# GpSimd takes more of the branch blocks' splits in a mixer kernel, and TensorE multiplies a sixth block ahead of the weights

## The chip, the cores and the metric

The kernel runs on all 8 cores of one Trainium2 chip. Every core works on its own 128 of the 1024 tokens (and on all of them where keys and values are concerned), and no core waits for another. The metric is the device time in microseconds (us) of the slowest core.

## The reference, cut to what matters

One encoder layer: a half-step SwiGLU network, a token mixer, a second half-step SwiGLU network, and a gated per-layer input. The change lies in the mixer:

```python
def token_mixer(u, w_in, ...):
    z = u @ w_in
    aq, ak, av, mq, mk, mv, mo, mg, bg = split_cols(z, IN_SIZES)
    ...
    ya = windowed_gqa(aq, ak, av, attn_sink) @ w_branch_attn
    mqk = silu(centred_depthwise_conv(concatenate([mq, mk], -1), conv_w, conv_b))   # 5 taps
    ...
    gates = (mg + b_gates)                    # input and forget gates of the mLSTM
    hm = mlstm_bidirectional(mq, mk, mv, li_fw, lf_fw, li_bw, lf_bw)
    ...
    hm = hm * sigmoid(mo)
    ym = hm @ w_branch_mlstm
    merged = sigmoid(bg[..., :D_MODEL]) * ya + sigmoid(bg[..., D_MODEL:]) * ym
    return merged @ w_out
```

## The kernel before, in words

All matrices are fp32. Each weight block (128 rows by 1024 numbers, `w_raw`) is split into a high part `w_hi` and a rest `w_lo`, so that three fast products (lines 462 to 464: high by high, high by low, low by high) give nearly the full precision. ScalarE writes `w_hi` (`split_hi`, line 444). VectorE writes `w_lo` (`split_lo`, line 448), or GpSimd does (`split_lo_pool`, line 453) for the blocks listed in `POOL_LO_SIG`. There are four places for split blocks (`SPLIT`), so ScalarE may split block b only when TensorE has consumed block b-4, and five raw places at this point, so SyncE's queue loads block b when block b-5 is split.

Blocks have numbers: `B_MK + h` are the key weights of the four mLSTM heads, and `B_SIG + 0` to `B_SIG + 23` the output gate and the branch gates (six groups of four; below they are called branch blocks 0 to 23). `sig_pe(pe, m)` multiplies branch block m: six matmuls of 512 columns. `splits(b)` in the program of ScalarE or VectorE means: do all splits up to block b that are still due on this engine.

Around the change the engines' programs are written out by hand, and semaphores alone tie them together.

TensorE: keys of head 3 (`B_MK + 3`), then branch blocks 0 to 4, then `weights_pe`. This makes nine arguments of the mLSTM weights (v = 0 to 8, lines 1719 to 1722), in two PSUM halves, so that v waits until ScalarE has taken the exponential of v-2. Before v = 0 it waits for all steps of the gate rows (`row_dve` 21, the last of which is line 1699), for the ScalarE copies at lines 1685 to 1690, and for the convolution of head 2. Branch blocks are put in between (`between`): 5 after v = 6, and 6 and 7 after v = 8. Then `scores_pe` (lines 1747 and 1753) needs the silu of all four heads' keys, and after it comes attention.

VectorE: the gate rows' steps up to line 1676 (`row_dve` 19), the convolution of head 2 (`convolve_keys(dve, 2)`: four edge operations, then four taps, each with a long operation on PSUM and SBUF and a short one on two SBUF tiles, line 1591), with the splits of branch blocks 3 and 4 after its third and fourth tap, then the rests of the gate rows (lines 1697 and 1699), the convolution of head 3, and the split of branch block 6.

ScalarE: high part of branch block 2, then `gates_parts_act` (five copies, lines 1685 to 1690, from `row_dve` 19 on), the high parts of 3 and 4, `keys_left` of head 3 (line 1562, for which the convolution of head 3 waits), the high part of 5, silu of head 2's keys, and then the nine exponentials (line 1732) with the high parts of 6 and 7 between them, a table load and the silu of head 3's keys (line 1567).

GpSimd: the splits of branch blocks 0 to 2, the transfer of `window` once TensorE is through with the keys (line 2572), a wait for `row_dve` 21, the splits of 5 and 7, a wait for all nine weights' arguments, and the later splits (9, 11, ...).

Of the kernel before, what the change touches and what calls it, by code (L numbers as in the profile page):

```python
# [88 lines left out]
B_SIG = B_MK + MH  # L89
N_SIG = 6  # L90
B_UT = B_SIG + 4 * N_SIG
# [11 lines left out]
SPLIT = 4  # L103

POOL_LO_NORM = ()
POOL_LO_SIG = tuple(B_SIG + n for n in (0, 1, 2)) + tuple(range(B_SIG + 5, B_UT + SPLIT, 2))
POOL_LO_MERGE = ()
POOL_LO = POOL_LO_NORM + POOL_LO_SIG + POOL_LO_MERGE
RAW, RAW_MORE, RAW_LAST = 5, 8, 2
# [71 lines left out]
def build(nc, t, out):  # L181
    with ExitStack() as ctx:
# [299 lines left out]
        def sems(text):  # L482
# [24 lines left out]
        bias_zero, gate_zeroed, row_act, row_dve, key_left, pad_done, conv_step, keys_ready = sems(  # L507
            "bias_zero gate_zeroed row_act row_dve key_left pad_done conv_step keys_ready")
# [1057 lines left out]
            act.wait_ge(conv_step, KEY_STEPS * (h + 1))  # L1566
            nc.scalar.activation(keys[:, h, :, :], keys[:, h, :, :], ACT.Silu).then_inc(keys_ready, 1)

        def convolve_keys(dve, h, between=lambda n: None):
            dve.wait_ge(key_left, h + 1)  # L1570
            acc = key_acc(h)
            first, last = slice(0, PAD), slice(P - PAD, P)
            if h:
                dve.wait_ge(conv_step, KEY_STEPS * h)

            nc.vector.tensor_tensor(edges[:, 1:NB, 0, :], acc[:, 0:NB - 1, last], pads[:, 1:NB, 0, :], ALU.mult)
            nc.vector.tensor_tensor(edges[:, 0, 0, :], acc[:, NB - 1, last], pads[:, 0, 0, :], ALU.mult)
            nc.vector.tensor_tensor(edges[:, 0:NB - 1, 1, :], acc[:, 1:NB, first], pads[:, 0:NB - 1, 1, :], ALU.mult)
            nc.vector.tensor_tensor(edges[:, NB - 1, 1, :], acc[:, 0, first], pads[:, NB - 1, 1, :], ALU.mult
                                    ).then_inc(pad_done, 1)  # L1580
            dve.wait_ge(pad_done, h + 1)
            for n, k in enumerate(k for k in range(TAPS) if k != PAD):
                if n:
                    dve.wait_ge(conv_step, KEY_STEPS * h + 2 * n)
                far = k - PAD
                if far < 0:
                    parts = [(slice(-far, P), acc[:, :, 0:P + far]), (slice(0, -far), edges[:, :, 0, PAD + far:PAD])]
                else:
                    parts = [(slice(0, P - far), acc[:, :, far:P]), (slice(P - far, P), edges[:, :, 1, 0:far])]
                for cols, src in parts:  # L1590
                    nc.vector.scalar_tensor_tensor(out=keys[:, h, :, cols], in0=src, scalar=tap(k, MH + h),  # L1591
                                                   in1=keys[:, h, :, cols], op0=ALU.mult, op1=ALU.add
                                                   ).then_inc(conv_step, 1)
                between(n)

# [81 lines left out]

        ROW_STEPS = 19  # L1680

        def gates_parts_act(act):

            act.wait_ge(row_dve, ROW_STEPS)
            nc.scalar.activation(gm_hi[:, :, :], row_a[:, :].rearrange("p (b n) -> p b n", n=P), ACT.Copy
                                 ).then_inc(row_act, 1)
            nc.scalar.activation(spread_hi[:, :, :], spread[:, :, :], ACT.Copy).then_inc(row_act, 1)
            nc.scalar.activation(sel_r[:, :, :], sel_in[:, :, :], ACT.Copy).then_inc(row_act, 1)
            nc.scalar.activation(heads_r[:, :, :], heads_in[:, :, :], ACT.Copy).then_inc(row_act, 1)
            nc.scalar.activation(order_r[:, :, :], order_in[:, :, :], ACT.Copy).then_inc(row_act, 1)  # L1690

        def own_max_exp(act):
            nc.scalar.activation(OWN_EM, OWN_EM, ACT.Exp).then_inc(row_act, 1)
# [840 lines left out]
        @block.gpsimd  # L2534
        def _(pool):
            nc.gpsimd.memset(ident[:, :], 0.0).then_inc(ident_zero, 1)
            pool.wait_ge(ident_zero, 1)
            nc.gpsimd.affine_select(out=ident[:, :], in_=ident[:, :], compare_op=ALU.not_equal, fill=1.0, base=0,
                                    pattern=[[-1, P]], channel_multiplier=1).then_inc(ident_ready, 1)
            nc.gpsimd.memset(eps[:, 0:1], EPS).then_inc(eps_ready, 1)  # L2540
            nc.gpsimd.memset(eps[:, 1:2], 4.0 * EPS).then_inc(eps_ready, 1)
            nc.gpsimd.memset(ones[:, :], 1.0).then_inc(eps_ready, 1)
            nc.gpsimd.memset(gate_bias[:, :], 0.0).then_inc(bias_zero, 1)

            start_pool(pool)
            pool.dma_start(sinks[:, :], t["attn_sink"].to_broadcast([P, AH])).then_inc(small_in, 16)
            pool.wait_ge(bias_zero, 1)
            by_head = t["b_gates"].rearrange("a (w g h) -> w (a h) g", w=2, g=2)
            for way in range(2):
                pool.dma_start(gate_bias[32 * way:32 * way + MH, :], by_head[way], allow_slow_non_contiguous=True  # L2550
                               ).then_inc(small_in, 16)
            pool.dma_start(pads[:, :, :, :].rearrange("p b s n -> p (b s n)"), table("pads")).then_inc(small_in, 16)
            pool.dma_start(rope[:, :, :, :].rearrange("p b s n -> p (b s n)"), table("rope")).then_inc(small_in, 16)
            for g in range(GROUPS):
                hidden_pool(pool, g)
            pool.dma_start(gain_a[:, :], row("ffn1_norm_post")).then_inc(gains_in, 16)
            pool.dma_start(gain_b[:, :], row("mix_norm_pre")).then_inc(gains_in, 16)
            mix_norm_pool(pool)

            pool.wait_ge(u_made, NB)  # L2560
            pool.dma_start(sel_in[:, :, :].rearrange("p b n -> p (b n)"), table("sel")).then_inc(tables_in, 16)
            pool.dma_start(heads_in[:, :, :].rearrange("p b n -> p (b n)"), table("heads")).then_inc(tables_in, 16)
            pool.dma_start(order_in[:, :, :].rearrange("p b n -> p (b n)"), table("order")).then_inc(tables_in, 16)
            pool.wait_ge(spilled, 16 * NB)
            pool.dma_start(den_sel[:, :, :].rearrange("p b n -> p (b n)"), table("den")).then_inc(tables_in, 16)
            convolve_queries(pool)
            own_columns(pool)
            for b in POOL_LO_SIG[:3]:
                split_lo_pool(pool, b)

            pool.wait_ge(*consumed(B_MK + MH - 1))
            pool.dma_start(window[:, :], table("window")).then_inc(window_in, 16)
            pool.wait_ge(row_dve, ROW_STEPS + 2)
            for b in POOL_LO_SIG[3:5]:
                split_lo_pool(pool, b)
            pool.wait_ge(arg_done, VB)
            pool.dma_start(mlstm_gain[:, :], row("mlstm_norm")).then_inc(mgain_in, 16)
            for b in POOL_LO_SIG[5:]:
                split_lo_pool(pool, b)
            pool.wait_ge(mgain_in, 16)  # L2580
            pool.wait_ge(sig_done, 1)
            gated = sig[:, 0:2, :].rearrange("p n m -> p (n m)")
            nc.gpsimd.tensor_tensor(gated, gated, mlstm_gain[:, :], ALU.mult).then_inc(gs_ready, 1)
            pool.wait_ge(gs_ready, 1)
            pool.dma_start(p_in[:, :], t["p"][:, :]).then_inc(p_loaded, 16)

            pool.wait_ge(ot_done, 1)
            for n, name in enumerate(("mix_norm_post", "ffn2_norm_pre", "ffn2_norm_post", "ple_norm_pre",
                                      "ple_norm_post")):
                pool.dma_start(gains[n][:, :], row(name)).then_inc(own_gains, 16)  # L2590

            pool.wait_ge(own_gains, 16 * 5)
            own_gains_pool(pool)
            for b in POOL_LO_MERGE:
                split_lo_pool(pool, b)
# [50 lines left out]
        def _(act):  # L2646
# [6 lines left out]
            splits = splitter(hi, act, 2)  # L2653
# [34 lines left out]
            splits(B_SIG + 1)  # L2688
            key_silu(act, 1)
            keys_left(act, 2)  # L2690
            splits(B_SIG + 2)
            gates_parts_act(act)
            splits(B_SIG + 4)
            keys_left(act, 3)
            splits(B_SIG + 5)
            key_silu(act, 2)
# [62 lines left out]
        def _(dve):  # L2759
# [6 lines left out]
            splits = splitter(lo, dve, 2, POOL_LO)  # L2766
# [42 lines left out]
            gates_dve_c(dve)  # L2809
            assert row_steps[0] == ROW_STEPS  # L2810
            splits(B_SIG + 2)
            convolve_keys(dve, 2, lambda n: splits(B_SIG + 1 + n) if n in (2, 3) else None)
            gates_parts_dve(dve)
            convolve_keys(dve, 3)
            splits(B_SIG + 6)
# [58 lines left out]
        def _(pe):  # L2874
            ffn1_pe(pe)
            project_pe(pe)
            for m in range(5):
                sig_pe(pe, m)

            def between(v):  # L2880
                for m in {6: (5,), 8: (6, 7)}.get(v, ()):
                    sig_pe(pe, m)
            weights_pe(pe, between)
            scores_pe(pe)
# [88 lines left out]
```

## Time and profile before

| what | us |
|---|---|
| median of the 3 runs shown (lowest, highest) | 1136.15 (1075.12, 1178.97) |
| time of the profiled execution | 1064.58 |
| its span on the slowest core, core 7 | 1062.7 |
| spans of the eight cores | 1053.3 to 1062.7 |
| TensorE, VectorE, ScalarE, GpSimd busy in the span | 1024.4, 794.8, 548.2, 192.7 |

The span runs from the first to the last instruction of a core; the time has 1.9 us more around it. All times of the trace are counted from the span's start on core 7. A busy time counts instructions that an engine has in hand, also while they are held up.

### The profile page before, as it was taken

What the parts mean: (1) busy time and instruction counts of PE and PEld (TensorE: products, weight loads), DVE (VectorE), ACT (ScalarE), POOL (GpSimd) and SP (SyncE); (2) the same over time, 40 slices, a digit from 0 to 9 for tenths busy, and PEclk for the clock granted to TensorE, in tenths of its full rate; (3) what the DMA queues carried; (4) which work ended last, traced back from release to release, by engine and by line L of the source; (5) the groups of instructions that cost most, each with busy time, mean ns of one, the idle gap of its engine ahead of it and who ended that gap; (6) DMA issues with size and microseconds to landing.
All of it is one profiled execution on the core that took longest, in us unless ns stands there. A gap on an engine that the chain in (4) does not pass through costs nothing.

```text
span 1062.7 us, 13544 instructions; the slowest of 8 cores (1053.3 to 1062.7 us)
## 1 busy us (share of the span) xinstructions
PE 1024.4 (96%) x4785; PEld 845.0 (80%) x4785; DVE 794.8 (75%) x1071; ACT 548.2 (52%) x851; POOL 192.7 (18%) x168
## 2 busy tenths in 40 slices
PE   6889999999999999999999999999989999999996
PEld 4678888888888888887888888898767789778875
DVE  6867667766766766665778888895976945989987
ACT  6543333333333333344444475664384754788776
POOL 3602202212221220220000000026233423000000
PEclk9999999999999999999999999999989999999999
DMA  7024343423423424489886665785134579999993
GB/s 219 16 77 126 92 99 110 115 75 109 136 73 108 121 87 107 133 241 266 275 257 221 192 208 152 222 231 178 47 119 149 169 218 304 326 322 319 325 311 115
DMA packets 128036, 185.10 MB, mean 174 GB/s; under 512 B 8827, under 2 KB 65201, under 8 KB 127970
## 3 DMA queue, kind: packets, MB, share of 16 engines
q1 hardware_dynamic: 119522, 153.98, 49.0%
q0 software_dynamic: 8448, 30.27, 8.6%
q8 instruction: 38, 0.62, 0.2%
q14 instruction: 28, 0.23, 0.1%
HBM read 159.31 MB, written 24.90 MB: 173 GB/s over the span
## 4 chain that ended last, share of the span: by engine, by line
PE 77%; DVE 11%; DMA 6%; ACT 3%; issue 2%; SPq 0%; DVEq 0%; ACTq 0%
PE acc L462 24%; PE acc L464 24%; PE acc L463 24%; DMA w_raw<-ffn_w 3%; DVE w_lo L448 3%; DVE keys L1591 2%; DMA down_raw<-ffn_w 2%; DVE item_lo L889 1%; ACT w_hi L444 1%; PE acc L1753 1%; PE acc L1747 1%; PE acc L2289 1%; DMA x_in<-x 1%; PE acc L779 1%; DMA w_raw<-w_in 1%
## 5 line engine op out<-in xcount | busy, mean ns | idle before, releaser
L448 DVE TENSOR_TENSOR w_lo<-w_raw,w_hi 128x1024 fp32r<-128x1024 f32 x135 | 170.4, 1287 | 39.3 <-ACT w_hi L444 37.7
L444 ACT ACTIVATE w_hi<-w_raw 128x1024 fp32r<-128x1024 f32 x150 | 156.3, 1057 | 63.0 <-PE acc L464 45.7
L462 PE MATMUL acc<-S_hi,item_hi 128*128 128x512 f32 x352 | 137.4, 390 | 2.7 <-ACT p_c L1020 2.7
L464 PE MATMUL acc<-S_hi,item_lo 128*128 128x512 f32 x352 | 137.0, 389 | 0.0
L463 PE MATMUL acc<-S_lo,item_hi 128*128 128x512 f32 x352 | 136.9, 389 | 0.0
L462 PE MATMUL acc<-item_hi 128*128 128x512 f32 x308 | 121.0, 393 | 2.4 <-DVE item_lo L889 2.4
L889 DVE TENSOR_TENSOR item_lo<-item_f,item_hi 128x512 fp32r<-128x512 f32 x88 | 76.5, 870 | 59.7 <-ACT item_hi L874 59.7
L464 PE MATMUL acc<-item_hi,item_lo 128*128 128x512 f32 x308 | 120.6, 391 | 0.0
L463 PE MATMUL acc<-item_lo,item_hi 128*128 128x512 f32 x308 | 120.4, 391 | 0.0
L874 ACT ACTIVATE item_hi<-down_raw 128x512 fp32r<-128x512 f32 x110 | 67.0, 626 | 76.1 <-PE acc L464 65.9
L462 PE MATMUL acc<-A_hi,item_hi 128*128 128x512 f32 x264 | 103.9, 393 | 0.8 <-DVE A_lo L700 0.7
L464 PE MATMUL acc<-A_hi,item_lo 128*128 128x512 f32 x264 | 103.7, 393 | 0.0
L463 PE MATMUL acc<-A_lo,item_hi 128*128 128x512 f32 x264 | 103.7, 393 | 0.0
L889 DVE TENSOR_TENSOR item_lo<-down_raw,item_hi 128x512 fp32r<-128x512 f32 x110 | 78.3, 729 | 28.9 <-ACT item_hi L874 28.1
L462 PEld LDWEIGHTS acc<-S_hi,item_hi 128*128 128x128 f32 x352 | 66.1, 188 | 16.8 <-issue 3.1
L889 DVE TENSOR_TENSOR item_lo<-quarter,item_hi 128x512 fp32r<-128x512 f32 x66 | 60.5, 916 | 24.7 <-ACT item_hi L874 24.7
L464 PEld LDWEIGHTS acc<-S_hi,item_lo 128*128 128x128 f32 x352 | 66.1, 188 | 13.8
L463 PEld LDWEIGHTS acc<-S_lo,item_hi 128*128 128x128 f32 x352 | 66.1, 188 | 13.6
L462 PEld LDWEIGHTS acc<-item_hi 128*128 128x128 f32 x308 | 58.2, 189 | 15.0 <-DVE item_lo L889 2.9
L874 ACT ACTIVATE item_hi<-item_f 128x512 fp32r<-128x512 f32 x88 | 55.5, 631 | 25.7 <-DVE item_f L910 18.1
L874 ACT ACTIVATE item_hi<-quarter 128x512 fp32r<-128x512 f32 x66 | 41.3, 629 | 51.5 <-PE acc L464 50.4
L464 PEld LDWEIGHTS acc<-item_hi,item_lo 128*128 128x128 f32 x308 | 58.1, 189 | 12.2
(367 smaller groups left out, 2107.8 us busy)
## 6 DMA issues: line engine op xcount, KB each, us to landing
w_raw<-ffn_w SPq DMA_DIRECT2D x66, 512.0 KB, 13.5
w_raw<-w_in SPq DMA_DIRECT2D x46, 512.0 KB, 5.3
quarter<-ffn_w SPq DMA_DIRECT2D x88, 256.0 KB, 4.8
down_raw<-ffn_w SPq DMA_DIRECT2D x88, 256.0 KB, 5.6
down_raw<-hid_dram SPq DMA_DIRECT2D x77, 256.0 KB, 4.6
hid_dram<-hid_sum POOLq DMA_DIRECT2D x11, 1024.0 KB, 6.5
hid_dram<-hid_f POOLq DMA_DIRECT2D x11, 512.0 KB, 3.4
x_in<-x SPq DMA_DIRECT2D x8, 512.0 KB, 9.7
```

The costliest lines, as they stand in the source:

```text
L444: nc.scalar.activation(w_hi[:, b % SPLIT, :], w_raw[raw_slot(b)][:, :], ACT.Copy).then_inc(whi_ready, 1)
L448: nc.vector.tensor_tensor(w_lo[:, b % SPLIT, :], w_raw[raw_slot(b)][:, :], w_hi[:, b % SPLIT, :].bitcast(F32), ALU.subtract).then_inc(wlo_ ...
L462: nc.tensor.matmul(acc, a_hi, b_hi, start=first, stop=False, skip_group_check=more)
L463: nc.tensor.matmul(acc, a_hi, b_lo, start=False, stop=False, skip_group_check=more)
L464: return nc.tensor.matmul(acc, a_lo, b_hi, start=False, stop=last, skip_group_check=more)
L779: mm = nc.tensor.transpose(turn_place(i)[:, k * P:(k + 1) * P], turn_source(x, b)[:, k * P:(k + 1) * P], ident[:, :])
L874: nc.scalar.activation(item_hi[:, m % SLOTS, :], item_source(m), ACT.Copy).then_inc(f1_hi, 1)
L889: nc.vector.tensor_tensor(item_lo[:, m % SLOTS, :], item_source(m), item_hi[:, m % SLOTS, :].bitcast(F32), ALU.subtract).then_inc(f1_lo, 1)
L1591: nc.vector.scalar_tensor_tensor(out=keys[:, h, :, cols], in0=src, scalar=tap(k, MH + h), in1=keys[:, h, :, cols], op0=ALU.mult, op1=ALU.a ...
L1747: mm = nc.tensor.matmul(bank(VB + b)[:, h * P:(h + 1) * P], keys[:, h, b, :], q_feat[:, h, :], start=True, stop=True)
L1753: mm = nc.tensor.matmul(DEN, den_sel[:, v, MH - 1 - h:MH - 1 - h + ROWS], weighed[:, v, h * P:(h + 1) * P], start=(v == 0 and h == 0), sto ...
L2289: return nc.tensor.matmul(late[3][:, cols], src[:, cols], by[:, :], start=first and k % 4 == 0, stop=not first and k % 4 == 3)
```

## The change

`POOL_LO_SIG` gains branch blocks 3 and 4, whose low parts GpSimd now makes instead of VectorE. GpSimd no longer waits for `row_dve` 21 before its next splits, which are 3, 4, 5 and 7; so 5 moves up too. VectorE's convolution of head 2 has no splits between its taps. ScalarE makes the high part of 3 ahead of the gate rows' copies, that of 4 after the second of the copies, and that of 5 after the last, ahead of `keys_left` of head 3. TensorE multiplies branch block 5 before the weights, 6 after v = 7, and 7 after v = 8.

```diff
-POOL_LO_SIG = tuple(B_SIG + n for n in (0, 1, 2)) + tuple(range(B_SIG + 5, B_UT + SPLIT, 2))
+POOL_LO_SIG = tuple(B_SIG + n for n in (0, 1, 2, 3, 4)) + tuple(range(B_SIG + 5, B_UT + SPLIT, 2))
...
-        def convolve_keys(dve, h, between=lambda n: None):
+        def convolve_keys(dve, h):
...
-                between(n)
...
-        def gates_parts_act(act):
+        def gates_parts_act(act, splits):
...
             nc.scalar.activation(spread_hi[:, :, :], spread[:, :, :], ACT.Copy).then_inc(row_act, 1)
+            splits(B_SIG + 4)
...
             nc.scalar.activation(order_r[:, :, :], order_in[:, :, :], ACT.Copy).then_inc(row_act, 1)
+            splits(B_SIG + 5)
...
-            pool.wait_ge(row_dve, ROW_STEPS + 2)
-            for b in POOL_LO_SIG[3:5]:
+            for b in POOL_LO_SIG[3:7]:
...
-            for b in POOL_LO_SIG[5:]:
+            for b in POOL_LO_SIG[7:]:
...
-            splits(B_SIG + 2)
-            gates_parts_act(act)
-            splits(B_SIG + 4)
+            splits(B_SIG + 3)
+            gates_parts_act(act, splits)
...
-            convolve_keys(dve, 2, lambda n: splits(B_SIG + 1 + n) if n in (2, 3) else None)
+            convolve_keys(dve, 2)
...
-            for m in range(5):
+            for m in range(6):
                 sig_pe(pe, m)
 
             def between(v):
-                for m in {6: (5,), 8: (6, 7)}.get(v, ()):
+                for m in {7: (6,), 8: (7,)}.get(v, ()):
```

## Rows read from the trace of the kernel before

**Rows 1.** Chain that ended last on the page, share by engine.

```profile
PE 77%; DVE 11%; DMA 6%; ACT 3%; issue 2%; SPq 0%; DVEq 0%; ACTq 0%
```

**Rows 2.** Busy time by stretch: start, length, busy (instructions) per engine, clock, DMA, GB/s.

```profile
core 7: us, PE busy (x) PEld busy (x) DVE busy (x) ACT busy (x) POOL busy (x), PEclk, DMA share, GB/s
...
774.10:780.00 5.90, 5.87 (x14) 4.50 (x15) 5.80 (x10) 4.13 (x5) 1.40 (x1) 0.50 0.61 178
780.00:790.60 10.60, 9.82 (x39) 6.40 (x38) 6.40 (x9) 9.43 (x14) 3.87 (x3) 1.00 0.40 106
...
880.00:920.00 40.00, 39.68 (x225) 34.11 (x224) 30.47 (x35) 26.95 (x38) 7.58 (x3) 1.00 0.99 317
```

**Rows 3.** Timeline of TensorE: start, length, line, tile, [idle before <- releaser].

```profile
774.13 0.80 PE L462 MATMUL acc<-w_hi,own_hi 128*128 128x512 f32 x1 [4.63 <-DVE w_lo L448]
...
779.41 0.63 PE L1719 MATMUL acc<-heads_r,gm_r 128*128 128x512 f32 x1
...
790.56 1.95 PE L1747 MATMUL acc<-q_feat,keys 128*128 128x128 f32 x16
```

**Rows 4.** Timeline of VectorE, same columns.

```profile
757.72 3.31 DVE L1656 TENSOR_TENSOR row_d<-row_c,row_a 64x1024 f32<-64x1024 f32 x1
...
767.48 0.68 DVE L1676 SCALAR_TENSOR_TENSOR spread<-heads_in,own_rows 64x512 f32<-64x512 f32 x1
...
768.62 1.27 DVE L1591 SCALAR_TENSOR_TENSOR keys<-acc,vecs,keys 128x1008 f32<-128x1008 f32 x1
769.80 0.23 DVE L1591 SCALAR_TENSOR_TENSOR keys<-edges,vecs,keys 128x16 f32<-128x16 f32 x1
...
772.85 1.22 DVE L448 TENSOR_TENSOR w_lo<-w_raw,w_hi 128x1024 fp32r<-128x1024 f32 x1
...
775.31 1.22 DVE L448 TENSOR_TENSOR w_lo<-w_raw,w_hi 128x1024 fp32r<-128x1024 f32 x1
776.56 1.35 DVE L1697 TENSOR_TENSOR gm_r<-row_a,gm_r 64x1152 fp32r<-64x1152 f32 x1
777.84 0.68 DVE L1699 TENSOR_TENSOR spread_r<-spread,spread_r 64x512 fp32r<-64x512 f32 x1
...
780.15 0.87 DVE L1591 SCALAR_TENSOR_TENSOR keys<-edges,vecs,keys 128x16 f32<-128x16 f32 x1
...
785.28 1.22 DVE L448 TENSOR_TENSOR w_lo<-w_raw,w_hi 128x1024 fp32r<-128x1024 f32 x1
```

**Rows 5.** Timeline of ScalarE, same columns.

```profile
768.20 1.17 ACT L1685 ACTIVATE gm_r<-row_a 64x1152 fp32r<-64x1152 f32 x1 [10.94 <-DVE spread L1676]
...
769.79 1.15 ACT L1688 ACTIVATE sel_r<-sel_in 128x1152 fp32r<-128x1152 f32 x1
...
771.67 1.99 ACT L444 ACTIVATE w_hi<-w_raw 128x1024 fp32r<-128x1024 f32 x2
...
785.45 1.09 ACT L444 ACTIVATE w_hi<-w_raw 128x1024 fp32r<-128x1024 f32 x1
...
787.27 1.17 ACT L1732 ACTIVATE weighed<-acc 128x512 f32<-128x512 f32 x2 [0.25 <-PE acc L1720]
788.46 1.28 ACT L1567 ACT_TABLE_LOAD   x1
789.75 1.06 ACT L1567 ACTIVATE keys<-keys 128x1024 f32<-128x1024 f32 x1
```

**Rows 6.** Timeline of GpSimd, same columns.

```profile
757.34 2.61 POOL L453 TENSOR_TENSOR w_lo<-w_raw,w_hi 128x1024 fp32r<-128x1024 f32 x1 [6.14 <-ACT w_hi L444]
765.72 0.59 POOL L2572 DMA_DIRECT2D window<-tables  x1 [5.77 <-PE acc L464]
778.61 2.38 POOL L453 TENSOR_TENSOR w_lo<-w_raw,w_hi 128x1024 fp32r<-128x1024 f32 x1 [12.29 <-DVE spread_r L1699]
786.62 2.39 POOL L453 TENSOR_TENSOR w_lo<-w_raw,w_hi 128x1024 fp32r<-128x1024 f32 x1 [5.63 <-ACT w_hi L444]
```

**Rows 7.** Waits of SyncE's queue from 700 us on: total, times, longest.

```profile
SPq L407 <- DVE o_sb L1938: 14.6, 1, 14.6
```

## The prediction

> **What bounds the kernel now.** I began with the chain that ended last. TensorE holds 77% of it and VectorE 11% [rows 1], so a change is worth what it does to TensorE's order of work, and the places where VectorE stands in the chain are those where TensorE waits for it. The busy times by stretch and TensorE's timeline show one such place in the part that is edited. From 769.50 to 774.13 us TensorE does nothing: branch block 3 waits 4.63 us for its low part from VectorE [rows 3]. Behind that gap the granted clock is 0.50, the lower of the two levels, until 780 [rows 2]. So blocks 3 and 4 take 774.13 to 779.41, 2.64 us each; at the higher level, half of that, 1.3. Then the weights start, at 779.41, and the scores at 790.56 [rows 3].
>
> VectorE's timeline says why block 3 is late: its split stands behind three taps of head 2's convolution, at 772.85. It also shows what the weights wait for: line 1699 ends at 777.84 + 0.68 = 778.52 [rows 4]. So the weights could have begun 0.89 us before TensorE was free for them. After that ScalarE leads: nine exponentials end at 788.44, then a table load and the silu of head 3's keys, until 790.81 [rows 5]. From the weights' start to there are 11.4 us.
>
> From 880 to 920 the DMA engines are busy 0.99 of the time at 317 GB/s [rows 2], but the queue's loads for that part waited 14.6 us for attention's output [rows 7]. A delay ahead of attention thus moves the tail as well. I count it in full.
>
> **How the time is counted.** The profiled execution took 1064.58 us, 1.9 around a span of 1062.7. The sum goes on that. The three runs shown are 1075.12, 1136.15 and 1178.97: the median is 71.6 us above the profiled execution, for the same program.
>
> **The change part by part.** *Removed from VectorE:* two splits. The first takes 772.85 to about 773.99 (1.14), the second 775.31 to 776.56 (1.25): **-2.4** [rows 4].
>
> *Added to GpSimd:* the same splits at 2.39 us each [rows 6], and block 5's, moved ahead of line 1697. GpSimd has nothing else to do then; after the `window` transfer (765.72 + 0.59) it stood idle 12.29 us until 778.61 [rows 6]. Taken alone, that is free. But GpSimd and VectorE get in each other's way. GpSimd's split of 757.34 lasts to 759.95; VectorE's line 1656, begun at 757.72, reads two SBUF tiles and lasts to 761.03, 3.31 us, of which it needs some 1.1 [rows 4, 6]. The short tap of 780.15 takes 0.87 in place of 0.23, and ends when GpSimd's split of 778.61 does (780.99) [rows 4, 6]. The long taps, which read PSUM, run through at 1.27. So a VectorE operation on two SBUF tiles, begun during a split, waits for the split's end.
>
> The Trainium skill states this as a rule that speaks against the change ("SBUF — State Buffer", section "SBUF: two separate sides"): the two engines share one pair of ports, held for a whole instruction, and the loser blocks entirely. By that rule alone, with each of the three splits costing VectorE its full length, the sum on the gate rows would be 3 x 2.39 - 2.4 = +4.8 us. The rows agree on the blocking, but VectorE loses only what is left of a split when it comes to such an operation.
>
> *Where the three splits fall.* Block 3: its high part needs TensorE's end with the keys, which releases GpSimd's `window` transfer at 765.72 [rows 6]; ScalarE takes about 1.0 [rows 5], and GpSimd asks at some 766.6. VectorE is then in the operation ahead of line 1676 and lets go just before 767.48 [rows 4]. GpSimd gets the ports, until 769.85. Line 1676 ends near 770.4 and not at 768.16: **+2.2**. ScalarE's gate copies wait for it; before, they began at 768.20, now at 770.4.
>
> Block 4: its high part comes after two copies (1.59, from 768.20 to 769.79 [rows 5]), at 772.0 to 773.05; GpSimd's split lasts from 773.1 to 775.5. A tap pair takes 1.41 (three between 768.62 and 772.85), with the short one 1.18 after the long one [rows 4]. The second short tap would start at 773.45 and waits to 775.5: **+1.9**.
>
> Block 5: three more copies (1.88, from 769.79 to 771.67 [rows 5]), its high part to 775.9, GpSimd's split from 775.95 to 778.35. The third short tap would start at 776.8: **+1.4**.
>
> In all 2.2 + 1.9 + 1.4 - 2.4 = **+3.1** on VectorE: line 1697 starts at 779.7 and not 776.56, line 1699 ends at 781.65 and not 778.52.
>
> *TensorE.* Block 3 starts at 769.9 behind block 2, and the gap of 4.63 goes. But block 4 waits for GpSimd until 775.5, 4.3 us after block 3 ends at 771.2: the gap has only moved. At the lower clock it ends at 778.1; block 5 (split by 778.35) takes until 781.0. The weights wait for VectorE until 781.7: **+2.3** against 779.41. What block 5 costs ahead of the weights is hidden by that wait; without the wait it would cost up to 2.64.
>
> *From the weights to the scores.* Block 5's 1.3 us between arguments 6 and 7 goes. But block 6 now stands ahead of argument 8, and its low part is VectorE's, behind head 3's convolution. That begins at 781.7 and takes 6.1 (from 778.54 to 785.28, less 0.64 of blocking [rows 4]), to 787.8; the split ends at 789.0. Block 6 takes until 790.4, argument 8 some 0.6 more, the last exponential 0.6 (two in 1.17), table load and silu 1.28 + 1.06 [rows 5], until 793.9. Before, this was 790.81: **+3.1**. Block 7's high part is there 7.1 us after the weights' start (786.54 before [rows 5]), so at 788.8; GpSimd gets the ports behind block 6's split and is done at 791.4, TensorE at 792.8, so the scores start at 792.8 with three heads and wait 1.1 us for the fourth. Part of the wait is won back, since two groups of scores are then nearly ready: I take **+2.6**.
>
> `keys_left` of head 3 comes about 2.7 us later behind block 5's high part, to about 777.1; head 3's convolution begins at 781.7 only, so this costs nothing (without that cover it would be those 2.7). SyncE's loads follow earlier splits of 3 to 5 and a later one of 6; their data is wanted only after the scores, which hides it.
>
> Sum: 1064.58 + 2.6 = 1067.2, **1067 us**. Bounds of the unknown: if VectorE slips line 1676 in ahead of GpSimd, 2.2 falls away and block 3 meets the first short tap instead (0.7 at least), about +1; if all three splits block in full, +4.8, with 0.8 for block 6. The likeliest case's own range is 1065 to 1071.
>
> **The rivals.** *Faster: GpSimd's splits pass beside VectorE.* The place is the short taps and line 1676; it decides if these do not wait. Then line 1699 ends at 778.52 - 2.4 = 776.1, block 5 is split by 776.1 and multiplied by 778.7 at the lower clock: weights 0.7 earlier, 1063.9. With the higher clock throughout they start at 777.4, 1062.6; more than the whole gap of 4.63 can't be won, 1060. Against it stand the two blocked operations [rows 4, 6]; for it, that a few tenths in ScalarE's order move a split off a short tap.
>
> *The delay is swallowed.* If the tail's transfers are the limit and begin on something that does not move, the time stays 1064.6. For it: DMA at 0.99 [rows 2]. Against it: the loads start with attention's output [rows 7].
>
> *Dearer: the clock.* TensorE has a gap of 4.3 us and then two short ones, so the lower clock may last through the weights. Blocks 6 and 7 then take 1.3 more each and the first argument 0.4: about +3.0 more, 1070. If the first two groups of scores (1.95 us [rows 3]) ran at that level too, as much again: 1072. Against it: the clock was back at 780, 5.9 us after TensorE resumed [rows 2].
>
> **How the numbers follow.** Forecast 0.60, faster 0.10, swallowed 0.15, dearer 0.15. All lie between 1060 and 1072, within 2% of before (21 us), which is about what a measurement of this kernel can tell from no change. Hence faster 0.02, same 0.95, slower 0.03, the outer ones for the spread of runs. That spread is also what the range must hold: a measured time may be that of an execution like the profiled one or one like the median shown, and nothing in this change decides which. The range goes from the best case that can be argued, 1060, to 1136.15 plus the 4.8 of full blocking, 1141; the highest run shown is left out.
>
> **What would show it.** In the changed kernel's trace: line 1676, or one short tap of head 2, above 2 us for each of GpSimd's splits of 3, 4 and 5; line 1699 ending 2 to 4 us later against the end of the keys; TensorE's gap ahead of block 4 instead of 3, and a new one ahead of the weights; block 6 waiting for VectorE ahead of argument 8. I am wrong if line 1699 ends earlier than before, or if the scores start later and the end does not.

## The result, and the profile after

Over 20 runs each, the changed kernel took 1076.48 us (median; 1073.27 to 1172.36) and the kernel before 1072.24 (1069.26 to 1193.35). Both lists hold a few executions in which the cores of a die ran at a lower clock (1094 us and above here), and the ratio leaves these out: **1.0037, 95% interval 1.0026 to 1.0049**. That is 4.0 us slower (2.8 to 5.3), and well within 2%. The profiled execution of the changed kernel took 1078.22 us, its slowest core, core 3, 1076.3. The clock of its eight cores was 0.986 to 0.993.

All marks below are counted from the start of the `window` transfer, the moment at which TensorE is through with the keys: 765.72 in the trace before [rows 6] and 766.41 in the one after. In the changed file the lines are moved by a few: line 1676 is 1675, 1697 is 1698, 1699 is 1700, and the scores are 1748 and 1754.

VectorE's timeline on core 3 of the changed kernel, columns as in [rows 4]:

```profile
768.20 2.77 DVE L1675 SCALAR_TENSOR_TENSOR spread<-heads_in,own_rows 64x512 f32<-64x512 f32 x1
...
772.61 0.23 DVE L1591 SCALAR_TENSOR_TENSOR keys<-edges,vecs,keys 128x16 f32<-128x16 f32 x1
772.87 1.28 DVE L1591 SCALAR_TENSOR_TENSOR keys<-acc,vecs,keys 128x1016 f32<-128x1016 f32 x1
774.06 2.03 DVE L1591 SCALAR_TENSOR_TENSOR keys<-edges,vecs,keys 128x8 f32<-128x8 f32 x1
776.12 1.28 DVE L1591 SCALAR_TENSOR_TENSOR keys<-acc,vecs,keys 128x1016 f32<-128x1016 f32 x1
777.31 1.62 DVE L1591 SCALAR_TENSOR_TENSOR keys<-edges,vecs,keys 128x8 f32<-128x8 f32 x1
...
781.69 0.68 DVE L1700 TENSOR_TENSOR spread_r<-spread,spread_r 64x512 fp32r<-64x512 f32 x1
...
788.50 1.22 DVE L448 TENSOR_TENSOR w_lo<-w_raw,w_hi 128x1024 fp32r<-128x1024 f32 x1
795.47 1.89 DVE L1766 SCALAR_TENSOR_TENSOR weighed<-acc,weighed 128x512 f32<-128x512 f32 x3 [5.75 <-PE acc L1748]
```

GpSimd's timeline of the same stretch:

```profile
767.36 3.06 POOL L453 TENSOR_TENSOR w_lo<-w_raw,w_hi 128x1024 fp32r<-128x1024 f32 x1 [0.35 <-ACT w_hi L444]
773.71 2.35 POOL L453 TENSOR_TENSOR w_lo<-w_raw,w_hi 128x1024 fp32r<-128x1024 f32 x1 [3.29 <-ACT w_hi L444]
776.53 2.37 POOL L453 TENSOR_TENSOR w_lo<-w_raw,w_hi 128x1024 fp32r<-128x1024 f32 x1 [0.48 <-ACT w_hi L444]
```

Read the two against each other. GpSimd's first split ends at 770.42, and line 1675, which had taken 0.68 us, takes 2.77. The second ends at 776.06, and the short tap of 774.06 takes 2.03 in place of 0.23. The third ends at 778.90, and the short tap of 777.31 takes 1.62. The long taps between them, which read PSUM, take their 1.28 with a split under way beside them. The gate rows' last rest ends at 782.37, mark 15.96; before it was 12.80 [rows 4].

TensorE's timeline on the same core, with the idle time before each instruction:

```profile
770.47 0.50 PE L462 MATMUL acc<-w_hi,own_hi 128*128 128x512 f32 x1 [0.28 <-POOL w_lo L453]
...
776.20 0.76 PE L462 MATMUL acc<-w_hi,own_hi 128*128 128x512 f32 x1 [4.08 <-DVE keys L1591]
...
782.42 0.50 PE L1720 MATMUL acc<-heads_r,gm_r 128*128 128x512 f32 x1 [0.81 <-DVE spread_r L1700]
...
789.77 0.50 PE L462 MATMUL acc<-w_hi,own_hi 128*128 128x512 f32 x1 [0.60 <-DVE w_lo L448]
...
793.52 0.83 PE L1748 MATMUL acc<-q_feat,keys 128*128 128x128 f32 x6
794.94 1.38 PE L1748 MATMUL acc<-q_feat,keys 128*128 128x128 f32 x10 [0.59 <-ACT keys L1567]
```

Block 3 now follows block 2 after 0.28 us. The gap of 4.63 [rows 3] has gone one block further: 4.08 ahead of block 4. (Its releaser is named as a VectorE tap; the split it needs, GpSimd's second, ends at 776.06, just ahead.) Then come 0.81 ahead of the weights, 0.60 at block 6 for VectorE's split, and 0.59 at the fourth head's keys. Busy time and clock by stretch (columns as in [rows 2]):

```profile
776.00:781.20 5.20, 5.00 (x11) 3.66 (x12) 5.10 (x6) 2.33 (x3) 2.42 (x2) 0.50 0.56 152
781.20:794.00 12.80, 10.20 (x39) 5.97 (x38) 8.35 (x15) 10.52 (x17) 3.11 (x2) 1.00 0.26 74
```

Blocks 4 and 5 run at the lower clock, the weights at the higher one again. And the waits of SyncE's queue from 700 us on:

```profile
SPq L407 <- DVE o_sb L1939: 14.9, 1, 14.9
```

The tail's loads still start with attention's output (14.6 us of waiting before, [rows 7]). That output comes from these VectorE operations, on core 7 before and on core 3 after; its mark is the end of the second one, 88.34 and 91.75:

```profile
853.30 0.76 DVE L1938 TENSOR_TENSOR o_sb<-acc,att 128x256 f32<-128x256 f32 x2
857.40 0.76 DVE L1939 TENSOR_TENSOR o_sb<-acc,att 128x256 f32<-128x256 f32 x2
```

### The profile page after: what moved, and what is told of

Its sections match the earlier page's. It is cut to its first block, busy times and chain, and to the rows that moved or that the text cites. A ratio compares the mean times of both kernels' runs of the same rounds, so it can differ in the third digit from the quotient of the medians.

```text
span 1076.3 us, 13543 instructions; the slowest of 8 cores (1056.7 to 1076.3 us)
## 1 busy us (share of the span) xinstructions
PE 1028.7 (96%) x4785; PEld 842.9 (78%) x4785; DVE 801.9 (75%) x1069; ACT 548.1 (51%) x851; POOL 199.1 (19%) x170
## 4 chain that ended last, share of the span: by engine, by line
PE 66%; DVE 14%; DMA 11%; ACT 4%; issue 3%; SPq 0%; DVEq 0%; ACTq 0%
PE acc L462 21%; PE acc L464 21%; PE acc L463 21%; DMA w_raw<-ffn_w 5%; DVE w_lo L448 3%; DVE keys L1591 3%; DMA down_raw<-ffn_w 2%; ACT w_hi L444 2%; DMA w_raw<-w_out 2%; DVE item_lo L889 1%; DMA quarter<-ffn_w 1%; PE acc L1754 1%; PE acc L1748 1%; PE acc L2290 1%; DMA w_raw<-u_dram 1%
## 5 line engine op out<-in xcount | busy, mean ns | idle before, releaser
L464 PEld LDWEIGHTS acc<-S_hi,item_lo 128*128 128x128 f32 x352 | 66.4, 189 | 13.9
L463 PEld LDWEIGHTS acc<-S_lo,item_hi 128*128 128x128 f32 x352 | 66.5, 189 | 13.7
L464 PEld LDWEIGHTS acc<-item_hi,item_lo 128*128 128x128 f32 x308 | 58.1, 189 | 12.2
```

Of the source, the lines that this page charges most:

```text
L463: nc.tensor.matmul(acc, a_hi, b_lo, start=False, stop=False, skip_group_check=more)
L464: return nc.tensor.matmul(acc, a_lo, b_hi, start=False, stop=last, skip_group_check=more)
```

## The experiments

*Theories.* **Ports:** VectorE loses what is left of a GpSimd split whenever it comes to an operation on two SBUF tiles. **Order:** TensorE's new order makes the scores late. **Tail:** what happens here does not reach the end as it is; the transfers behind attention decide.

The marks are those of the slowest core of each profiled execution; the ratio is to the kernel before, run on the same chip in turn, with its 95% interval. The experiments ran on three chips, on which the kernel before had medians of 1065.69, 1065.41 and 1065.02 us.

| kernel | line 1676 ends | last rest ends | weights start | first score product | ratio |
|---|---|---|---|---|---|
| before (core 7) | 2.4 | 12.8 | 13.7 | 25.9 | 1 |
| changed (core 3) | 4.6 | 16.0 | 16.0 | 29.1 | 1.0037 (1.0026 to 1.0049) |
| changed, once more (core 0) | 4.6 | 16.0 | 16.0 | 29.1 | 1.0032 (1.0018 to 1.0046) |
| short splits (core 4) | 2.4 | 10.7 | 10.7 | 23.8 | 0.9987 (0.9978 to 0.9997) |
| wait for line 1676 (core 3) | 2.5 | 13.9 | 13.9 | 27.0 | 1.0008 (0.9995 to 1.0022) |
| TensorE's old order (core 2) | 4.5 | 15.9 | 16.0 | 29.4 | 1.0021 (1.0008 to 1.0034) |
| before, with pure delay (core 5) | 2.5 | 15.6 | 15.6 | 28.5 | 1.0034 (1.0023 to 1.0044) |
| quarters (core 3) | 2.9 | 12.2 | 15.6 | 28.0 | 1.0016 (1.0003 to 1.0030) |
| changed, long taps first (core 1) | 0.4 | 11.2 | 11.3 | 24.8 | 0.9998 (0.9985 to 1.0010) |
| long taps first, two waits (core 2) | 0.4 | 9.2 | 9.2 | 21.9 | **0.9972 (0.9960 to 0.9985)** |
| before, long taps first (core 4) | 0.4 | 11.3 | 11.7 | 24.1 | 0.9991 (0.9981 to 1.0001) |
| quarters, old order (core 2) | 1.0 | 10.4 | 10.5 | 23.0 | 0.9992 (0.9982 to 1.0002) |

In every kernel with the old tap order two to four cores have line 1676 at 1.0 and all marks about 1.4 earlier (in the changed kernel's two profiles 2 and 4 of 8 cores). There GpSimd comes too late for line 1676; the changed kernel's last rest then ends at 12.4, and 11.4 before. The last row is such a core; its others stand at 2.9, 12.2 and 24.5.

**Short splits.** The three splits do 16 of 1024 columns.

```diff
+            w = slice(0, 16 if b - B_SIG in (3, 4, 5) else 1024)
-            nc.gpsimd.tensor_tensor(w_lo[:, b % SPLIT, :], ...
+            nc.gpsimd.tensor_tensor(w_lo[:, b % SPLIT, w], ...
```

> The changed kernel, but GpSimd's splits of branch blocks 3, 4 and 5 do only 16 of their 1024 columns (this part of the low halves is left out). Marks are counted from the start of the window transfer (the end of the keys on TensorE); in six of eight cores they are, before / after: line 1676 ends 2.45 / 4.5, the gate rows' last rest ends 12.8 / 15.9, the first score product on VectorE starts 25.7 / 29.0. Port theory (VectorE waits behind GpSimd's splits): line 1676 ends at 2.5, the last rest at 10.5, the first score product at 23.5, and the time is 2 us below before (ratio 0.998). Order theory (TensorE's new order makes the scores late): the last rest at 10.5 too, but the first score product still 3 us behind before, 28 to 29, and the time 3 us above before (1.003).

Measured: last rest 10.7, first score product 23.8, ratio 0.9987. With GpSimd out of the way the same order of TensorE makes the scores 2.1 us *earlier* than before. The order theory falls here; it needed them at 28 or later. The ports theory was right in all marks to 0.3 us. The ratio is about 1.4 us off the time. That bounds the rival "faster" from above: short splits also hand blocks 3 to 5 to TensorE sooner than whole splits that pass beside VectorE would.

**Waiting for line 1676, and the old order.** Two parts undone, one at a time.

```diff
+            pool.wait_ge(row_dve, ROW_STEPS)
             for b in POOL_LO_SIG[3:7]:
```

> The changed kernel, with GpSimd waiting for line 1676 (row_dve 19) before its split of block 3. Same marks. Port theory: line 1676 ends at 2.45 as before; the three splits now meet the first three short taps and cost 0.75, 1.15 and 1.45 us, so the last rest ends at 13.7 and the first score product starts at 26.8, 1 us behind before (ratio 1.001). Order theory: the first score product stays at 29 (1.003).

```diff
-            for m in range(6):
+            for m in range(5):
...
-                for m in {7: (6,), 8: (7,)}.get(v, ()):
+                for m in {6: (5,), 8: (6, 7)}.get(v, ()):
```

> The changed kernel with TensorE's order of before: blocks 0 to 4 ahead of the weights, 5 after argument 6, 6 and 7 after argument 8. Port theory: the last rest ends at 15.9 as in the changed kernel, the first score product starts at 28.8 and the time stays 3 to 4 us above before (1.003 to 1.004). Order theory: the first score product returns to 25.7 and the time to that of before (1.000).

Measured: with the wait, last rest 13.9 (13.7 expected), first score product 27.0 (26.8), ratio 1.0008: the blocked row operation was worth 2.1 us at the scores. With the old order, 15.9 and 29.4 (28.8 expected), ratio 1.0021 (1.003 to 1.004 expected), whose interval overlaps with the changed kernel's. Going back to TensorE's old order made the first score product 0.3 us later, not earlier, so the new order was not what made it late.

**A pure delay.** The kernel before, with line 1697 three times over (the two waits that count these steps are raised by two).

```diff
+            for n in range(2):
+                nc.vector.tensor_tensor(gm_lo[:, :, :], ...).then_inc(row_dve, 1)
+                dve.wait_ge(row_dve, ROW_STEPS + n + 1)
             nc.vector.tensor_tensor(gm_lo[:, :, :], ...).then_inc(row_dve, 1)
```

> The kernel before, with line 1697 done three times over on VectorE (same values), some 2.7 us of pure delay in the place where the change loses 3.1, and nothing else touched. If a delay here is carried to the end in full: the last rest ends at 15.5, attention's output comes at 91.0 in place of 88.2, and the time is 2.7 us above before (1.0025). Rival, the tail's transfers swallow it: attention's output at 91.0 but the time as before (1.000). Rival, the tail makes it larger: 1.004 or more.

VectorE's timeline on core 5, the two added operations and the one that was there:

```profile
771.91 2.74 DVE L1698 TENSOR_TENSOR gm_r<-row_a,gm_r 64x1152 fp32r<-64x1152 f32 x2
774.68 1.35 DVE L1701 TENSOR_TENSOR gm_r<-row_a,gm_r 64x1152 fp32r<-64x1152 f32 x1
```

Measured: the last rest 2.8 us later, attention's output at 91.3, ratio 1.0034, which is 3.6 us (2.5 to 4.7). So a delay in this place reaches the end in full; the rival that the tail swallows it falls. Whether the tail adds anything is inside the interval and stays open.

**Quarters.** GpSimd's three splits in four instructions each, and then the same with the old order of TensorE.

```diff
+            parts = 4 if b - B_SIG in (3, 4, 5) else 1
+            for n in range(parts):
+                w = slice(n * 1024 // parts, (n + 1) * 1024 // parts)
```

> The changed kernel, with GpSimd's splits of branch blocks 3, 4 and 5 cut into four instructions of 256 columns each. If the ports are held for one instruction at a time, a VectorE operation waits for one quarter (about 0.65 us) and not for the rest of a whole split: line 1676 ends at 3.1 after the start of the window transfer (4.5 in the changed kernel), the last rest at 12.5 to 13 (15.9), the first score product starts at 26 (29.0), and the time is that of before within 0.1% (ratio 0.999 to 1.001). If GpSimd's work as such slows VectorE, whatever its cut: 15.9 or later, and 1.004.

GpSimd's timeline with the quarters on core 3, one split a line, then VectorE's line 1676 and the two rests:

```profile
762.36 3.90 POOL L456 TENSOR_TENSOR w_lo<-w_raw,w_hi 128x256 fp32r<-128x256 f32 x4 [0.36 <-ACT w_hi L444]
767.03 2.82 POOL L456 TENSOR_TENSOR w_lo<-w_raw,w_hi 128x256 fp32r<-128x256 f32 x4 [0.77 <-ACT w_hi L444]
769.86 4.38 POOL L456 TENSOR_TENSOR w_lo<-w_raw,w_hi 128x256 fp32r<-128x256 f32 x4
```

```profile
763.18 1.11 DVE L1679 SCALAR_TENSOR_TENSOR spread<-heads_in,own_rows 64x512 f32<-64x512 f32 x1
770.73 1.79 DVE L1702 TENSOR_TENSOR gm_r<-row_a,gm_r 64x1152 fp32r<-64x1152 f32 x1
772.45 1.20 DVE L1704 TENSOR_TENSOR spread_r<-spread,spread_r 64x512 fp32r<-64x512 f32 x1
```

VectorE's part came as expected: line 1676 (here 1679) ends at 2.9, the last rest at 12.2. But the three splits take 3.90, 2.82 and 4.38 us and not 2.39. The second, which meets almost only long taps, has 0.4 us more for the cut; the first and the third lie beside row operations and wait for these in turn. So block 5's split ends at 774.24, mark 12.8, no earlier than in the changed kernel (12.5). TensorE multiplies it at the lower clock (0.50 from 774.2 to 777.0), and the weights begin behind it at 15.6, ratio 1.0016. The ports were right and the forecast of the time was not: I had left out what the cut costs GpSimd, most of it waiting for VectorE.

> The kernel with the splits in quarters, and TensorE's order of before (block 5 after argument 6, blocks 6 and 7 after argument 8). With the quarters the last rest ended at 12.2 but the weights began at 14.4 to 15.6, behind block 5. If it is block 5's place ahead of the weights that holds them: they begin at 13 or earlier, the first score product starts at 25.2 or earlier (26.4 to 28.2 with the quarters alone, 25.7 before), ratio 0.999. If block 4 is as late: the weights at 14 or later, ratio 1.001.

With block 5 back between the arguments, the weights began at 12.3 on most cores, right behind the last rest (10.5 on most cores of the early kind), and the ratio came to 0.9992. So here TensorE's new order did cost: a block whose split is late must not stand ahead of the weights.

**Long taps first.** If only operations on two SBUF tiles wait, the four long taps (PSUM) should run first, as a stretch of 5.2 us in which GpSimd is free, and then the four short ones. This was tried on the changed kernel, on the changed kernel with two more waits and TensorE's old order, and on the kernel before.

```diff
-            for n, k in enumerate(k for k in range(TAPS) if k != PAD):
-                if n:
-                    dve.wait_ge(conv_step, KEY_STEPS * h + 2 * n)
...
+            for n, (k, cols, src) in enumerate(longs + shorts):
+                if n:
+                    dve.wait_ge(conv_step, KEY_STEPS * h + n)
```

> The changed kernel with the taps of every head's convolution in another order: the four long ones, which read PSUM, and then the four short ones, which read two SBUF tiles. Port theory: the splits of blocks 0 and 1, which now cost the short taps of heads 0 and 1 about 2 us each, meet long taps and cost nothing, so line 1676 ends at -1.2 (4.5 in the changed kernel); the splits of 4 and 5 still meet the short taps of head 2; the last rest ends at 11.4, the first score product starts at 24.5, ratio 0.999. If the blocking is not by what the operation reads, nothing moves: last rest 15.9, ratio 1.004.

VectorE on core 1 of that kernel, then GpSimd:

```profile
763.64 5.20 DVE L1594 SCALAR_TENSOR_TENSOR keys<-acc,vecs,keys 128x1008 f32<-128x1008 f32 x4
768.87 3.10 DVE L1594 SCALAR_TENSOR_TENSOR keys<-edges,vecs,keys 128x16 f32<-128x16 f32 x4
```

```profile
763.68 4.91 POOL L453 TENSOR_TENSOR w_lo<-w_raw,w_hi 128x1024 fp32r<-128x1024 f32 x2 [0.36 <-ACT w_hi L444]
769.03 2.37 POOL L453 TENSOR_TENSOR w_lo<-w_raw,w_hi 128x1024 fp32r<-128x1024 f32 x1 [0.43 <-ACT w_hi L444]
```

Two whole splits, 4.91 us, fit beside the long taps and cost nothing (5.20 for four). The third meets the short ones: 3.10 in place of 1.05. That loss of 2.05 us is what the next kernel takes away. The last rest came at 11.2, the first score product at 24.8, ratio 0.9998, all near what was expected, but the way there was another: line 1676 ended at 0.4 and not at -1.2, and one split met short taps where two had been expected. These two errors cancelled, which is luck.

```diff
-            for b in POOL_LO_SIG[3:7]:
+            pool.wait_ge(row_dve, ROW_STEPS)
+            for b in POOL_LO_SIG[3:5]:
+                split_lo_pool(pool, b)
+            pool.wait_ge(row_dve, ROW_STEPS + 2)
+            for b in POOL_LO_SIG[5:7]:
                 split_lo_pool(pool, b)
```

> The kernel of the run above, with GpSimd's split of block 3 waiting for line 1676 and that of block 5 for the gate rows' last rest, and TensorE's order of before. Port theory: only the split of block 4 meets short taps; the last rest ends at 9 (12.8 before), the first score product starts at 22 (25.7 before), the time is 3 to 4 us below before (ratio 0.9965). Otherwise: no gain, 1.000 or more.

VectorE on core 2, then GpSimd:

```profile
764.68 5.20 DVE L1594 SCALAR_TENSOR_TENSOR keys<-acc,vecs,keys 128x1008 f32<-128x1008 f32 x4
769.91 1.05 DVE L1594 SCALAR_TENSOR_TENSOR keys<-edges,vecs,keys 128x16 f32<-128x16 f32 x4
```

```profile
764.80 4.85 POOL L453 TENSOR_TENSOR w_lo<-w_raw,w_hi 128x1024 fp32r<-128x1024 f32 x2 [0.42 <-ACT w_hi L444]
773.03 2.40 POOL L453 TENSOR_TENSOR w_lo<-w_raw,w_hi 128x1024 fp32r<-128x1024 f32 x1 [3.38 <-DVE spread_r L1703]
```

In head 2's convolution no split meets a short tap any more. The last rest ends at 9.2, the first score product starts at 21.9, and the ratio is **0.9972**: 3.0 us below before (1.6 to 4.3). This version beats both kernels. (The 9 that was expected for the last rest is luck again: line 1676 came 1.6 later than assumed, and the split of block 4, which was to cost about 2, cost nothing.)

> The kernel before, with the long taps first and then the short ones; blocks 3 and 4 stay on VectorE, split after the fourth long and the last short tap. Port theory: the splits of blocks 0 and 1 on GpSimd no longer hold up short taps; line 1676 ends at -1.2 (2.45 before), block 3 is multiplied at 5.3 (8.4 before), the last rest ends at 9.4 (12.8), the first score product starts at 22.3 (25.7), the time is 3 us below before (ratio 0.997). If the ports are not the cause, 1.000.

On the kernel before, the new tap order alone moved the first score product by 1.8 us, ratio 0.9991 (1.0 us, with an interval that just reaches past 1). I expected 3.4 and 3 us. Line 1676 ended at 0.4 and not at -1.2. Head 1's convolution shows most of the reason, first its blocked short tap in the kernel before on core 7, then the four long and the four short taps in this kernel on core 4, with a row operation further on:

```profile
749.23 1.99 DVE L1591 SCALAR_TENSOR_TENSOR keys<-edges,vecs,keys 128x8 f32<-128x8 f32 x1
```

```profile
742.40 5.20 DVE L1594 SCALAR_TENSOR_TENSOR keys<-acc,vecs,keys 128x1008 f32<-128x1008 f32 x4
747.63 1.23 DVE L1594 SCALAR_TENSOR_TENSOR keys<-edges,vecs,keys 128x16 f32<-128x16 f32 x4
...
753.71 2.42 DVE L1660 TENSOR_TENSOR own_rows<-row_c,row_b 64x128 f32<-64x128 f32 x1
```

The loss of 1.76 us at that short tap is gone, and one of 1.98 in head 0. But the new order is itself dearer: four long and then four short taps that nothing holds up take 6.3 us (5.20 and 1.05), where four pairs take 5.8 (1.45 each). That is 0.5 us for each convolution, two of them ahead of line 1676, and I had not counted it. What is left of the difference is small: 0.2 us of the short taps above, and a start of head 0's convolution 0.5 us later against the marks. GpSimd's split of block 2 gives nothing back either way: it holds up a row operation in both kernels, line 1656 before [rows 4, 6], and here line 1660, which is 1657 before and takes 0.28 us there. Either way it costs 2.1 us.

The kernel with two waits differs from this one in that GpSimd has blocks 3 and 4, beside the long taps, and ScalarE makes their high parts earlier. Its first score product is 2.2 us earlier again, and its ratio lower, though the two intervals overlap by a hair. So by the marks the idea of the change pays, once the splits stand where VectorE does not need the ports.

> The changed kernel itself, on the chip of these runs. Port theory: last rest at 15.9, first score product at 29.0, ratio 1.003 to 1.004. Rival, that its loss belonged to the chip it was first timed on: 1.000.

The changed kernel's marks were the same here and its ratio 1.0032, beside 1065.02 for the kernel before. The loss does not belong to the first occasion alone.

## Why the prediction was right or wrong, point by point

*The splits against VectorE: right.* Line 1676 lost 2.09 us (2.77 against 0.68; forecast 2.2), the second short tap 1.8 (1.9), the third 1.4 (1.4), and the last rest ended 3.2 us later (3.1) at marks 15.96 and 12.80. Short splits took these losses away together; the wait took away the one at line 1676, and the long taps first, with two waits, those at the short taps. The bound "VectorE slips line 1676 in, about +1" is the case of the early cores: 12.4 against 11.4.

*TensorE's gap: right.* It moved from block 3 to block 4 (4.08; forecast 4.3), a second one came ahead of the weights, and block 6 waited for VectorE ahead of argument 8. The scores started at mark 27.1, 2.3 later (forecast 2.2).

*"Part of the wait is won back ... I take +2.6": mis-sized.* This step put 2.6 in place of the +3.1 that I had just worked out for the fourth head's keys. The first score product is 3.1 us later (29.1 against 25.9), and attention's output, at 91.75 against 88.34, 3.4 on these two cores. Nothing was won back. TensorE had only three heads of the first group done (the six matmuls at 793.52); the second group stands behind the fourth head, VectorE's first product waits for a group of all four heads, and the later groups keep that distance. The sum should have kept 3.1, which lies inside the measured 2.8 to 5.3.

*"The sum goes on that" (1064.58 as the base): this step failed, and it made 1067 wrong as a time.* The profiled execution was 7.7 us below the median of the kernel before over 20 runs, 1072.24, and below the lowest of them, 1069.26. Read against that median, 1067 says faster, where the sum said slower by 2.6. The base is not the same everywhere: on the three chips of the experiments the kernel before has medians of 1065.0 to 1065.7. The traces show the time behind attention differing from one execution to another: from attention's output to the end the slowest core takes 208.6 us in the profile before, 218.1 in the first one of the changed kernel, and 211.5 when the same changed kernel was profiled once more. Whether the kernel before was that much slower there on the first occasion no trace shows, and why stays open. The range up to 1141 was set by the three runs first shown, two of them far above the other 1075.12, and is so wide that the measured 1076.48 lying in it tells little. With 1072.24 as base and 3.1 as sum the time would have been 1075.3.

*The rivals.* "Faster" falls: the splits do not pass. "Swallowed" falls by the pure delay. "Dearer: the clock" does not hold either: blocks 4 and 5 ran at the lower level, as blocks 3 and 4 had before, and from 781.2 the clock was 1.00.

The Trainium skill's rule ("SBUF — State Buffer", section "SBUF: two separate sides"), that the pair is held for a whole instruction and the loser blocks entirely, agrees with the traces read here. What VectorE lost is the part of each split that was left when it came, 2.1, 1.8 and 1.4 us of splits of 2.35 to 3.06 us, and not their full length, which the prediction's +4.8 had counted.

## What to carry to other kernels

Before work is given to GpSimd, list what VectorE does in those microseconds. A GpSimd operation on SBUF beside VectorE operations that read PSUM cost nothing here; beside a short operation on two SBUF tiles it cost up to its own length, twice what the same split costs on VectorE itself. Grouping VectorE's PSUM operations into one stretch and holding GpSimd back to it by waits, with TensorE's old order, turned 1.0037 into 0.9972, although the grouping itself costs 0.5 us for each convolution. And before a sum is put on one profiled execution, compare that with the runs it is to be measured against: here the base was off by more than the effect.

## What the runs showed of the hardware that I had not expected

Cutting GpSimd's split of 1024 columns into four made it dearer in two ways. Where it met almost only long taps, the four took 2.82 us, 0.70 each, against 2.39 for the whole, and a split of 16 columns took 0.22 us where nothing held it up; my estimate from the 2.39 and the 0.22 is about 0.2 us for each instruction and 2.1 ns for each column. Where it lay beside row operations, it took 3.90 and 4.38 us, because each quarter can wait again. And two waiting engines took turns: in the quarters' run VectorE's line 1676 lost 0.43 us (1.11 against 0.68) with three more quarters due, so GpSimd did not keep the ports between its instructions.
